# New order of loads and jobs, alternating VectorE jobs with exact waits, and two output tiles between the halves of u, in a hybrid state-space block

## The diff under test

It does five things at once.

1. The order of loads, the buffer of each tile, the order of the output tiles and the places of the small jobs are all new. Parts of x come one tile of 128 rows at a time in ScalarE's and VectorE's programs instead of four at a time. The blocks of b and the core's own rows of x are loaded earlier, and buffer 16 takes one early tile.
2. VectorE's jobs become generators. `beside` alternates the instructions of two of them, and each wait names the instruction that it needs, no longer the last one issued.
3. Output tiles 8 and 9 (`MIXED`) go through TensorE after the first half of u, into banks 4 and 5, and VectorE adds them to the residual (`part`) ahead of the second half's jobs. They no longer stand among the output tiles after u.
4. B u is computed in two 64-column halves per block.
5. The phase table is made per round instead of per two rounds, the scans and products of the states are split by real and imaginary part, and the first warming matmuls are 8 instead of 12.

```diff
-    t = [("u", 0, 0), ("rows", 3, 0), ("u", 0, 1), ("v", 0, 0), ("v", 0, 1), ("v", 0, 2), ("v", 0, 3), ("v", 1, 0),
-         ("rows", 2, 0), ("v", 1, 1), ("v", 1, 2), ("u", 0, 2), ("v", 1, 3), ("rows", 1, 0), ("pool", 0, 0),
-         ("u", 0, 3), ("rows", 0, 0), ("u", 1, 0), ("u", 1, 1), ("u", 1, 2), ("u", 1, 3), ("out", 8, 0),
-         ("glu", 0, 0), ("out", 9, 0), ("out", 10, 0), ("glu", 1, 0), ("out", 0, 0), ("out", 11, 0), ("out", 12, 0),
...
+    t = [("u", 0, 0), ("v", 0, 0), ("u", 0, 1), ("v", 0, 2), ("rows", 3, 0), ("v", 0, 1), ("rows", 2, 0), ("v", 0, 3), ("v", 1, 3), ("v", 1, 0), ("v", 1, 1), ("v", 1, 2), ("u", 0, 2), ("rows", 1, 0), ("rows", 0, 0), ("u", 0, 3), ("pool", 0, 0), ("out", 9, 0), ("out", 8, 0), ("u", 1, 0), ("u", 1, 2), ("glu", 0, 0), ("u", 1, 1), ("u", 1, 3), ("out", 14, 0), ("out", 0, 0), ("glu", 1, 0), ("out", 2, 0), ("out", 11, 0), ("out", 1, 0), ("out", 10, 0), ("out", 5, 0), ("out", 15, 0), ("out", 12, 0), ("out", 4, 0), ("out", 13, 0), ("glu", 0, 1), ("glu", 1, 1), ("out", 6, 0), ("out", 3, 0), ("out", 7, 0)]
...
+MIXED = [8, 9]
...
-        place(AT["u", 0, 3], 15, ("lamTr", 1))
-        place(AT["u", 0, 3], 15, ("Z", 0))
-        place(AT["u", 0, 3], 15, ("lamTi", 1))
-        place(AT["u", 1, 0], 3, ("ut", 0))
-        place_bu(0, (AT["u", 1, 0], 7), (AT["u", 1, 0], 8), (AT["u", 1, 0], 9), (AT["u", 1, 0], 10))
-        place_bu(1, *((AT["u", 1, 1], 15),) * 4)
...
         place(AT["u", 0, 3], 15, ("lamTr", 1))
+        place(AT["u", 0, 3], 15, ("mix", 8))
+        place(AT["u", 0, 3], 15, ("mix", 9))
+        place(AT["u", 1, 0], 1, ("Z", 0))
+        place(AT["u", 1, 0], 4, ("lamTi", 1))
+        place(AT["u", 1, 0], 9, ("ut", 0))
+        place(AT["u", 1, 0], 10, ("bu part", 0))
+        place(AT["u", 1, 0], 15, ("bu part", 1))
+        place(AT["u", 1, 1], 0, ("bu part", 2))
+        place(AT["u", 1, 1], 1, ("Z", 1))
+        place(AT["u", 1, 1], 2, ("bu", 0))
...
+            def alone(job):
+                for _ in job:
+                    pass
+
+            def beside(job, other):
+
+                for _ in job:
+                    next(other, None)
+                alone(other)
...
+            beside(low_parts(("x", 15)), low_parts(("w", 6)))
+            beside(lam_table(1), chained(low_parts(("w", 7)), phase_table(1)))
+            small_dve("pmx", 0)
             token_rstd()
+            alone(low_parts(("w", 8)))
+            small_dve("part", 0)
+            small_dve("part", 1)
+            alone(low_parts(("w", 9)))
+            alone(state_in_front(0))
...
+                if kind == "mix":
+                    n = AT["out", r, 0]
+                    wait_weights(pe, n)
+                    if r == MIXED[0]:
+                        pe.wait_ge(pmx_rdy, 1)
+                    for b in range(2):
+                        ins = halves(4 + b, pmx[:, slot4(r - 8), :], raw[RAW_SLOT[n]][:, 2 * NW * b:2 * NW * b + 2 * NW],
+                                     r == MIXED[0], r == MIXED[-1])
+                        if r == MIXED[-1] and b == 0:
+                            ins.then_inc(mixed, 1)
+                    ins.then_inc(w_used, 1)
+                    return
...
-                            ins = mm(ps[:, 6 + c, OWN * k:OWN * k + OWN], bb[rows, o + P * n:o + P * n + P],
-                                     u_ownT[rows, n, :], start=True, stop=True)
+                            for q in range(2):
+                                ins = mm(ps[64 * q:64 * q + 64, 6 + c, OWN * k:OWN * k + OWN],
+                                         bb[rows, o + P * n + 64 * q:o + P * n + 64 * q + 64], u_ownT[rows, n, :],
+                                         start=True, stop=True)
...
-                        pe.wait_ge(pmx_rdy, 1)
+                        pe.wait_ge(part_rdy, 2)
...
-            for _ in range(12):
+            for _ in range(8):
                 mm(ps[:, 7, :], ident, cs[:, 0:NW], start=True, stop=True)
```

More of the change, by code:

```diff
@@ L105, with late, last_early @@
     RAW_SLOT.append(RAW_SLOT[-SLOTS])
-S_LAM, S_Z, S_H3, S_H, S_HI, S_RAW_B, S_B, S_C, S_U, S_LAMT = 4, 5, 9, range(6, 14), 14, 15, 16, 17, 18, 19
-BEFORE_LAM, BEFORE_Z, BEFORE_H3 = (RAW_SLOT.index(k) for k in (S_LAM, S_Z, S_H3))
-LATE_FROM, GFIN_AT = 3, 53
+S_LAM, S_Z, S_H, S_HI, S_RAW_B, S_B, S_C, S_U, S_LAMT = 4, 5, range(6, 14), 14, 15, 16, 17, 18, 19
+GFIN_AT = 53
+MIXED = [8, 9]
+def late(n):
+    kind, a = STREAM[n][:2]
+    return kind in ("gate", "up", "down", "glu") or kind == "out" and a not in MIXED
+def last_early(slot):
+    return max((n for n in range(41) if RAW_SLOT[n] == slot and not late(n)), default=None)
 ROW_ORDER = [3, 2, 1, 0]
@@ new lines, in emit @@
+        place(AT["u", 1, 3], 15, ("lamTi", 2))
+        place(AT["u", 1, 3], 15, ("ut", 1))
+        place(AT["u", 1, 3], 15, ("C", 1))
+        place(AT["out", 11, 0], 3, ("bu part", 8))
+        place(AT["out", 15, 0], 1, ("bu part", 9))
+        place(AT["out", 15, 0], 1, ("bu part", 10))
+        place(AT["out", 15, 0], 3, ("bu", 2))
+        place(AT["out", 13, 0], 1, ("Z", 2))
+        place(AT["out", 13, 0], 1, ("lamTr", 3))
+        place(AT["out", 12, 0], 1, ("lamTi", 3))
+        place(AT["out", 12, 0], 3, ("bu part", 12))
@@ L352, in emit @@
+        place(AT["out", 12, 0], 3, ("bu part", 13))
+        place(AT["glu", 0, 0], 0, ("Z", 3))
+        place(AT["glu", 0, 0], 1, ("bu part", 14))
+        place(AT["glu", 0, 0], 2, ("bu", 3))
+        place(AT["glu", 1, 0], 2, ("C", 2))
         place(AT["glu", 1, 0], 3, ("C", 3))
@@ L360, in emit @@
         aux_order = [j for n in PE_ORDER for s in range(-1, 16) for j in after.get((n, s), ())
-                     if j[0] not in ("bu part", "xp", "v", "pool")]
+                     if j[0] not in ("bu part", "xp", "v", "pool", "mix")]
         aux_count = {j: n + 1 for n, j in enumerate(aux_order)}
@@ L432, in load @@
                     wait_tile(sp, RAW_BEFORE[n])
-                if n >= LATE_FROM and slot not in RAW_SLOT[LATE_FROM:n]:
+                if late(n) and not any(late(m) and RAW_SLOT[m] == slot for m in range(n)):
                     if slot in S_H:
@@ L458, in _ @@
             sp.dma_start(near[:, :], x_near).then_inc(xn_full, 16)
+            load_x(0)
             load(0)
-            load_x(0)
             load_x(1)
-            for n in range(1, 5):
-                load(n)
+            load(1)
+            load(2)
             load_x(2)
-            for n in range(5, 13):
-                load(n)
+            load(3)
+            load(4)
+            load(5)
+            load(6)
+            load(7)
+            load(8)
             sp.dma_start(c_in[:, :, :, :], c_raw_in).then_inc(c_full, 16)
+            load(9)
+            load(10)
+            load(11)
+            load(12)
             load(13)
             load_x(3)
-            for n in range(14, 20):
-                load(n)
+            load(14)
+            load(15)
+            load(16)
             sp.wait_ge(near_sq, 1)
+            wait_early(sp, S_B)
             sp.dma_start(bb[:, :], blocks).then_inc(bb_full, 16)
-            for n in range(20, 41):
-                load(n)
-            wait_tile(sp, AT["out", 15, 0])
             sp.dma_start(res_row[:, :, :], x_own).then_inc(xo_full, 16)
+            load(17)
+            load(18)
+            load(19)
+            load(20)
+            load(21)
+            load(22)
+            load(23)
+            load(24)
+            load(25)
+            load(26)
+            load(27)
+            load(28)
+            load(29)
+            load(30)
+            load(31)
+            load(32)
+            load(33)
+            load(34)
+            load(35)
+            load(36)
+            load(37)
+            load(38)
+            load(39)
+            load(40)
             for n in range(41, TILES):
@@ L647, in _ @@
             small_act("near sq", 0)
+            x_hi(0)
             small_act("near root", 0)
+            x_hi(1)
             hi(0)
-            x_hi(0)
             small_act("pms", 0)
-            x_hi(1)
+            x_hi(2)
+            small_act("trig", 0)
+            small_act("xp", 0)
             hi(1)
-            small_act("trig", 0)
-            for r in range(8):
-                small_act("xp", r)
+            x_hi(3)
+            x_hi(4)
+            x_hi(5)
+            small_act("xp", 1)
@@ L657, in _ @@
+            hi(2)
+            small_act("xp", 2)
+            x_hi(6)
+            small_act("xp", 3)
+            x_hi(7)
+            small_act("xp", 4)
+            x_hi(8)
+            x_hi(9)
+            small_act("xp", 5)
+            small_act("xp", 6)
+            small_act("xp", 7)
             small_act("rows", 3)
-            hi(2)
-            x_hi(2)
+            small_act("rows", 2)
             hi(3)
-            small_act("rows", 2)
             hi(4)
             hi(5)
+            x_hi(10)
@@ L664, in _ @@
+            small_act("rows", 1)
+            x_hi(11)
+            small_act("lamTr", 0)
```

(110 more changed lines are left out.)

596 lines of the change are left out of this document (298 added, 298 removed).

## The program it belongs to

```python
h = rms_norm(x, norm_mix)                       # x: 512 x 2048, float32
u, v = split(h @ w_in)                          # 1024 + 1024 columns
# u: S5 state-space mixer, 64 groups of 16 channels, 64 complex states each
bu = einsum('blgh,gph->blgp', u, b_bar)
states = associative_scan(lam_bar, bu)          # over positions
y = real(einsum(states, cmat)) + d_skip * u
g = gelu(y)
y_ssm = g * sigmoid(g @ w_glu + b_glu)
# v: trailing means of 2/4/8/16 positions minus the token, then a map per group
y_pool = (einsum('blkc,kcd->blkd', pooled, w_pool) + b_pool) * pool_scale
x = x + concat([y_ssm, y_pool]) @ w_out
x = x + (silu(rms_norm(x) @ w_gate) * (rms_norm(x) @ w_up)) @ w_down   # width 5632
return rms_norm(x, norm_final)
```

## Baseline

| | |
|---|---|
| time, median of 3 runs | 647.23 us (645.78 to 648.74) |
| span of the profiled execution, slowest core | 639.1 us |
| spans of its 8 cores | 629.7 to 639.1 us |
| mean granted clock, die 0 and die 1 | 0.949 and 0.926 |
| TensorE, VectorE, ScalarE busy | 481.6, 192.1, 91.9 us |
| bytes moved by the core, mean rate | 190.80 MB, 299 GB/s |
| in the chain that ended last | PE 32%, DMA 30%, SyncE's queue 27% |

### Profiler output for the unedited kernel

How to read it: one execution, slowest core, us unless ns; L and a number is a source line. 1 busy time by engine, 2 the same in 40 slices (tenths; PEclk the granted TensorE clock), 3 DMA queues, 4 the chain that set the end, 5 groups by cost and what they waited for, 6 DMA issues and landing times.

```text
span 639.1 us, 8289 instructions; the slowest of 8 cores (629.7 to 639.1 us)
## 1 busy us (share of the span) xinstructions
PE 481.6 (75%) x3178; PEld 292.2 (46%) x3178; DVE 192.1 (30%) x453; ACT 91.9 (14%) x154; POOL 3.9 (1%) x8
## 2 busy tenths in 40 slices
PE   7799897999989729999966665666666766666664
PEld 3666676788854513565433242433324232333311
DVE  3876867589888861200000000000000000000001
ACT  3832354211130111200000000000000000000011
POOL 0000000000000000000000000000000000000000
PEclk9799798897988858999999999999999999999998
DMA  8989955055587999999999999999999999999991
GB/s 256 331 266 285 332 176 194 0 198 198 198 298 278 320 347 345 332 336 348 339 340 339 340 341 345 342 339 333 342 343 340 347 336 345 332 346 347 337 358 70
DMA packets 26646, 190.80 MB, mean 299 GB/s; under 512 B 2976, under 2 KB 2976, under 8 KB 3744
## 3 DMA queue, kind: packets, MB, share of 16 engines
q1 hardware_dynamic: 26608, 190.28, 87.1%
HBM read 189.74 MB, written 0.52 MB: 298 GB/s over the span
## 4 chain that ended last, share of the span: by engine, by line
PE 32%; DMA 30%; SPq 27%; DVE 5%; issue 3%; ACT 2%; DVEq 0%; ACTq 0%
DMA raw<-weights 28%; SPq L452 26%; PE ps L1269 11%; PE ps L1424 4%; PE ps L1425 4%; PE ps L1426 4%; PE ps L1344 3%; DMA xs<-xT 2%; PE ps L1292 2%; PE ps L1359 2%; PE ps L1315 1%; PE ps L1323 1%; ACT U L541 1%; DVE lam L770 1%; DVE lam L745 1%
## 5 line engine op out<-in xcount | busy, mean ns | idle before, releaser
L1269 PE MATMUL ps<-raw,H 128*64 128x256 f32 x1408 | 166.7, 382 | 72.6 <-DMA raw<-weights 72.6
L1269 PEld LDWEIGHTS ps<-raw,H 128*64 128x64 f32 x1408 | 108.2, 137 | 134.0 <-issue 104.0
L1269 PE MATMUL ps<-raw,F 128*64 128x512 f32 x352 | 84.7, 600 | 41.0 <-DMA raw<-weights 41.0
L1169 DVE SCALAR_TENSOR_TENSOR fr<-ps,fin,sl 128x256 f32<-128x256 f32 x11 | 5.3, 484 | 338.3 <-PE ps L1269 338.3
L1269 PEld LDWEIGHTS ps<-raw,F 128*64 128x64 f32 x352 | 25.1, 136 | 89.5 <-issue 89.2
L1424 PE MATMUL ps<-w_hi,H_hi 128*128 128x512 f32 x128 | 54.2, 423 | 0.0
L1425 PE MATMUL ps<-w_lo,H_hi 128*128 128x512 f32 x128 | 51.6, 403 | 0.0
L1426 PE MATMUL ps<-w_hi,H_lo 128*128 128x512 f32 x128 | 51.2, 400 | 0.0
L641 ACT COPY F<-ps 128x256 f32<-128x256 f32 x11 | 4.1, 372 | 176.8 <-PE ps L1277 176.8
L1424 PEld LDWEIGHTS ps<-w_hi,H_hi 128*128 128x128 f32 x128 | 25.3, 197 | 8.2 <-issue 2.7
L634 ACT ACTIVATE sl<-ps,fin 128x256 f32<-128x256 f32 x11 | 5.2, 473 | 163.4 <-PE ps L1269 163.4
(11 more groups left out here) (164 smaller groups left out, 367.3 us busy)
## 6 DMA issues: line engine op xcount, KB each, us to landing
raw<-weights SPq DMA_DIRECT2D x169, 1024.0 KB, 32.4
xs<-xT SPq DMA_DIRECT2D x4, 1024.0 KB, 14.6
raw<-x_rows SPq DMA_DIRECT2D x4, 1024.0 KB, 10.9
bb<-blocks SPq DMA_DIRECT2D x1, 1536.0 KB, 10.9
near<-x_near SPq DMA_DIRECT2D x1, 640.0 KB, 6.3
c_in<-c_in SPq DMA_DIRECT2D x1, 512.0 KB, 13.0
res_row<-x_own SPq DMA_DIRECT2D x1, 512.0 KB, 11.5
gfin<-norm_final SPq DMA_DIRECT2D x2, 256.0 KB, 12.7
```

The costliest lines, as they stand in the source:

```text
L1269: ins = mm(ps[OWN * h:OWN * h + OWN, bank, at_:at_ + n], stationary, moving[:, n * h:n * h + n], start=first, stop=last)
```

## Expected

The prediction took TensorE's u phase, holding buffers, then from about 190 us the weight stream as bounds. It summed 3.3 + 3 + 2 + about 2 to roughly 10 us off the median: 637 us, range 625 to 648.

## Timing with the edit

Run time went down by 1.5%.

The changed kernel took 637.83 us (median of 4 runs, 632.42 to 641.84) where the kernel before took 647.57 us in the same session (4 runs, 645.78 to 648.74). The ratio is 0.9848 with a 95% interval of 0.9816 to 0.988: about 10 us less. In some executions of any of these kernels the cores of one die have a lower granted clock and take longer; every median in this document is of the other executions.

A forecast was written before the change was run, and what follows sets the result against it.

The forecast's parts named there:

- The stream bounds the end, and TensorE's way through u decides when it can run: Weight stream bounds from about 190 us; before that TensorE's u phase holds its buffers, some 29 us of stream lost.
- Two output tiles fill the gap between the halves: Between the halves of u, two pooling output tiles fill about 3.3 us idle and perhaps save 3 us of half clock.
- B u in 64-column halves saves 2 us: B u costs 18.2 us in 128 matmuls; two 64-column halves beside each other may save 2 us before the stream is full.
- The opening and the tiles together save about 2 us: Reordered opening, VectorE's waiting and 2 MB loaded earlier: about 2 us in the sum; the 2 MB at most 6 us.
- The alternated jobs save little: Alternated VectorE jobs save a little waiting; savings in the states chain at 222 to 236 us are worth nothing, stream at 1.00.
- The way to the slower side: Before u's second half, output tiles wait for the pooling mix; TensorE idles 10 us, about 655 us; slower by over 0.5%: 0.18.

## Looking back

### Why the prediction held in its number and only in part in its account

The main cause, first. The changed kernel is faster because TensorE gets through u earlier and so gives the buffers back to the stream of weights earlier. In the mean of the 8 cores the last matmul of u starts at 164.8 us instead of 168.8, 3.7 MB more have been moved by 200 us, and the cores end 6.2 us earlier; the time fell by 10 to 16 us on three occasions (ratios 0.9848, 0.9823 and 0.9753). **Within the new order this hangs on VectorE's alternating jobs**: with the same order of loads and the same exact waits, but the paired jobs run one after the other, the kernel took 641.0 us where the changed one took 626.3 us on the same chip, and its ratio to the kernel before was 0.9986 (0.996 to 1.0013). The whole gain was gone. The path runs through two places.

- *Before the end of u.* A pair of one lam step and one ph step takes 2.81 us alternating and 3.60 us in turn. The pooling mix was ready at 96.2 us instead of 102.2 in the mean of the cores (94.0 and 103.5 on core 3). TensorE, which in turn was idle 5.6 us between the halves of u, was idle 0.3 us. The last matmul of u started at 163.4 us instead of 172.6, and by 180 us the stream was 3.0 MB ahead, some 9 us at 340 GB/s.
- *After the end of u.* From 180 to 300 us the run in turn fell another 2.4 MB behind, some 7 us. A second run shows how: with only the late jobs in turn, and waits for the last instruction, u ended as early as ever (163.3 us), and the kernel took 637.35 us, 8.2 us more than the changed kernel with B u in whole columns (629.2 us) on the same chip. TensorE stood 2.6 to 8.1 us, by core, for VectorE's result of a C step, the loaded output tiles behind it kept their buffers, and the mean DMA share from 180 to 200 us was 0.62 where the changed kernel has 0.90 to 0.95.

Much of what the alternation pays for was put there by the new order itself: in the kernel before no output tile stands in front of the second half of u, so none waits there for the pooling mix. In these runs in turn three pairs also had their order turned round. Whether another order in turn, with the pooling mix ahead of a table, would do as well was not tried, so what is shown is the worth of alternating against this one order.

Each step of the prediction:

**The stream bounds the end, and TensorE's way through u decides when it can run.** Right for the difference between the two kernels. From 280 us on the DMA share is 0.96 before and after; core 3 had 5.1 MB more by 200 us and ended 9.9 us earlier. The stream was as full after 200 us before as after the change. But an early end of u is not enough: the run with the late jobs in turn had it and was still late.

**Two output tiles fill the gap between the halves: 3.3 us of idle and about 3 us of half clock, on the path.** The gap is filled, but what it saves was counted wrong. TensorE's idle time between the halves fell from 4.5 to 0.3 us in the mean of the cores. The clock had fallen there on cores 1, 3, 5 and 6 only: on core 3 the 64 small matmuls behind the idle time took 3.68 us at 0.50, and 2.08 us at 1.00 after the change, eight transposes 1.94 and 1.04 us, together 2.5 us; on cores 0, 2, 4 and 7 the clock stayed at 1.00 and nothing could be saved. The Trainium skill, "TensorE: Matmul & The Clock Gate", section "Part 1: The HAM clock gate (the "warmup" mystery)", says that the array's clock falls to half when TensorE has been idle and comes back when it has been busy; core 3 agrees, with u's matmuls starting every 0.43 us at 0.50 and every 0.23 us at 1.00. Against this stand the tiles' own matmuls, 3.65 us, and the small matmuls that moved from between the halves into the second half, which got 3.1 us longer. The two stretches together, from the end of the first half to the last matmul of u, took 68.6 instead of 70.5 us in the mean, 1.9 us less and not 6.3. Moving the two tiles back behind u, with a fitted order of loads, made the end of u 1.6 us later (165.0 us in the mean) and cost 22.0 us. So their worth is not on TensorE's path but in the stream: 2 MB are loaded and used before it has to stand. Without them it was 2.2 MB behind at 140 us, some 7 us, where the prediction had 6 us at most and about 2 in its sum together with the opening. Another 10 us (12 on core 3) is a stop of the stream at 220 to 240 us. How much of that is the tiles' and how much is due to the list of buffers, which lost two entries, can't be told.

**B u in 64-column halves saves 2 us.** Not seen. The groups got shorter, 0.68 us against 1.10, which is 1.6 times as fast; the Trainium skill, "TensorEngine Tiling (Array Packing)", section "Theoretical Speedup", gives up to 2 times for a dimension of 64 or less, and the trace lies within that. But with B u whole again the ratio was 0.9788 (0.9764 to 0.9813), between those of the changed kernel, and u ended at 163.9 us against 163.3 in a run with the halves on the same chip. In halves a group then waits 2.14 us for VectorE; the shorter group moved a wait and hardly an end. The times alone would not resolve 2 us here, as no changed kernel ran on that chip.

**The opening and the tiles together save about 2 us.** Too low. With the opening of the kernel before (loads, buffers, order of ScalarE and VectorE, 12 warming matmuls) the changed kernel took 642.1 us against 635.4: 6.7 us for the opening alone, in which the alternation went too. The first matmul of u with a low part of x comes at 19.0 instead of 31.7 us on core 5, and the first half of u ends at 96.1 instead of 100.9 us in the mean of cores 4 to 7. Between the two kernels themselves the first half ends 2.1 us earlier in the mean.

**The alternated jobs save little, and what they save in the chain of states behind u is worth nothing, as the stream runs at 1.00 there.** This is the step that failed. It read the DMA share of the old order, at 222 to 236 us, as if it would hold for the new one. In the new order output tiles stand between the small jobs from the end of u on and hold their buffers while TensorE waits for VectorE; there the alternation with its exact waits is worth some 7 to 8 us, and 14.7 us in all.

**The way to the slower side: the pooling mix stands behind two tables, TensorE idles 10 us, 655 us.** The mechanism exists, and the alternation avoids it. In turn TensorE waited 6.6 us for the mix at exactly this place on core 3, and the kernel was at 0.9986 of the kernel before, or at 1.0041 with waits for the last instruction too. In the changed kernel the wait was 0.41 us or none.

So terms that were too low (stream, opening, alternation) made up for one that was too high (the path between the halves) and one that did not show (B u), and that 637 us met 637.8 is luck. The effects don't add up either: without the opening the changed kernel loses 6.7 us, without the alternation 14.7, without the two tiles between the halves 22.0, against 10 to 16 us gained in all, because the lists were fitted to each other. Each number is what the new schedule loses without that part, not what the part would bring to the old one, which was not tried.

### What to carry to other kernels

When loads are held by buffers, an engine with slack in busy time can still set the end: ask which loaded tile sits behind its result, and don't price its waits by the DMA share of a schedule that will change. Idle time that is filled with work from later is not time saved at that place; it is worth what the later place is worth. Where VectorE runs a chain in which each instruction needs the one in front, try another job's instruction between them. A schedule whose order, buffers and jobs were fitted together is taken apart one piece at a time, and the losses need not add to the gain; with the two output tiles behind u, two orders of the late loads gave ratios of 1.0326 and 1.01.

### What was not expected of the hardware

- A dependent VectorE instruction on 128x512 float32 started 0.80 us after the one it waits for, an independent one 0.60 to 0.61 us: 0.19 us for each such wait, at 128x256 0.52 against 0.34 us. The Trainium skill, "VectorE: DVE Perf Modes", section "The DRAIN you can't avoid", tells of eight copies that took the same time with a semaphore after each and with one after the last only, and says that the semaphore costs nothing extra there. For the additions and products of these tables the traces differ, and the measurement decides: the wait cost 0.19 us where the next instruction needed the one just in front, and nothing where another stood between.
- The exact waits alone show no gain. Against the changed kernel of the same chip, the jobs in turn cost 14.1 us with waits for the last instruction and 14.7 us with exact waits. In a chain where each instruction needs the one in front the two waits are the same; the exact ones are needed so that two chains can alternate.
- After nearly the same idle time the clock fell on some cores and not on others. In the kernel before, TensorE stood 2.94, 3.34, 2.96 and 3.37 us in front of the 64 small matmuls on cores 1, 3, 5 and 6, and these took 3.6 to 3.7 us; on cores 0, 2, 4 and 7 it stood 3.11, 2.80, 2.71 and 2.73 us, and they took 2.1 us. So a clock term read from one core does not hold for the eight.
- The same kernel before took medians of 647.0, 642.7 and 640.8 us on three chips, and the changed kernel 635.4 and 626.3 on two of them: 11.6 and 14.5 us apart, in ratios 0.9823 (0.9787 to 0.9859) and 0.9753 (0.9714 to 0.9792). The gain itself may depend on the chip by as much as a term of the sum.
